# The residual taken from the tile of x and added by TensorE

### What does this kernel compute?

```python
h = _rmsnorm(x, norm_w)                       # x: 256 x 2048, float32
u = h @ w_in
...
y_a = (o_a * silu(az)) @ w_br_attn
y_r = (o_r * silu(rz)) @ w_br_ret
merged = sigmoid(ga) * y_a + sigmoid(gr) * y_r
x = x + merged @ w_out                        # w_out: 2048 x 2048
```

### Which lines change?

The transfer of `x_own` is gone. The columns of x come rolled so that the core's own 1024 columns lie first, and the rows of `w_in` and the norm's weights come in the same order. Before `uT` overwrites the tile of x, VectorE copies the core's own 64 rows of it to `res`. Each output part then begins with two matmuls of an identity with `res`, which open the accumulation in PSUM. At the end of a part VectorE copies PSUM to `out_s` where it added.

```diff
@@ loads (SP)
-                if u == GR_T_AT[0]:
-                    sp.dma_start(res[:, :], x_own).then_inc(res_loaded, 16)
@@ VectorE
                 if u == X_SPLIT_AT:
+                    nc.vector.tensor_copy(res[OWN, :, :].rearrange("p a n -> p (a n)"), x_s[OWN, 1, 0:HALF]
+                                          ).then_inc(res_ready, 1)
...
-                        dve.wait_ge(res_loaded, 16)
                         dve.wait_ge(wide_done, STEPS * W_OUT + OUT_STEPS * (part + 1))
-                        nc.vector.tensor_tensor(out_s[:, cols], wide_acc[(W_OUT + part) % 2][:, 0:OUT_NB], res[:, cols],
-                                                ALU.add).then_inc(out_ready, 1)
+                        nc.vector.tensor_copy(out_s[:, cols], wide_acc[(W_OUT + part) % 2][:, 0:OUT_NB]
+                                              ).then_inc(out_ready, 1)
@@ TensorE, out_products
                 if c == 0:
                     claim(W_OUT + part)
+
+                    pe.wait_ge(res_ready, 1)
+                    for a in range(2):
+                        nc.tensor.matmul(acc[a * CHUNK:(a + 1) * CHUNK, 0:OUT_NB], tab[OWN, OWN],
+                                         res[OWN, a, part * OUT_NB:(part + 1) * OUT_NB], start=True, stop=False)
...
-                                               start=(kt == 0), stop=(kt == KT - 1))
+                                               start=False, stop=(kt == KT - 1))
@@ host
+    own_first = [np.roll(np.arange(D), -half * HALF) for half in range(2)]
...
-        x_seen[SEQ - seen:] = x0[:seen]
+        x_seen[SEQ - seen:] = x0[:seen][:, own_first[half]]
```

More of the change, by code:

```diff
@@ L120, in __call__, with hybrid_block_kernel @@
         self.engine.wait_ge(self.sem, self.n)
-def hybrid_block_kernel(nc, x, x_own, stream, w_out, vectors, tables, decay, out):
+def hybrid_block_kernel(nc, x, stream, w_out, vectors, tables, decay, out):
     KV_AT = after_deep(D_KV)
@@ L226, in hybrid_block_kernel @@
         decay_s, o = sb("decay_s", [P, RET_COLS], o)
-        res, o = sb("res", [P, NB], o)
+        res, o = sb("res", [P, 2, NB], o)
         tab, o = sb("tab", [P, T_COLS], o)
@@ L270, in hybrid_block_kernel @@
         last_loaded, decay_loaded = [sem(f"last_loaded{k}") for k in range(OUT_KT)], sem("decay_loaded")
-        tab_loaded, vec_loaded, res_loaded = sem("tab_loaded"), sem("vec_loaded"), sem("res_loaded")
+        tab_loaded, vec_loaded, res_ready = sem("tab_loaded"), sem("vec_loaded"), sem("res_ready")
         out_ready, out_stored = sem("out_ready"), sem("out_stored")
@@ L828, in out_products @@
                 part, c = n // OUT_STEPS, n % OUT_STEPS
+                acc = wide_acc[(W_OUT + part) % 2]
                 if c == 0:
                     claim(W_OUT + part)
+                    pe.wait_ge(res_ready, 1)
+                    for a in range(2):
+                        nc.tensor.matmul(acc[a * CHUNK:(a + 1) * CHUNK, 0:OUT_NB], tab[OWN, OWN],
+                                         res[OWN, a, part * OUT_NB:(part + 1) * OUT_NB], start=True, stop=False)
                 if part == 0:
@@ L841, in out_products @@
                     for a in range(2):
-                        ins = nc.tensor.matmul(wide_acc[(W_OUT + part) % 2][a * CHUNK:(a + 1) * CHUNK, 0:OUT_NB],
+                        ins = nc.tensor.matmul(acc[a * CHUNK:(a + 1) * CHUNK, 0:OUT_NB],
                                                own_cols(W_OUT, kt), w[:, k, a, :],
-                                               start=(kt == 0), stop=(kt == KT - 1))
+                                               start=False, stop=(kt == KT - 1))
                 ins.then_inc(wide_done, 1)
@@ L1016, in given @@
         return nc.dram_tensor(name, shape, F32, kind="ExternalInput").ap()
-    x, x_own = given("x", (SEQ, D)), given("x_own", (P, NB))
+    x = given("x", (SEQ, D))
     stream = given("stream", (len(UNITS) - OUT_UNITS, P, UNIT_ELEMS))
@@ L1022, in build_program @@
     out = nc.dram_tensor("out", (P, NB), F32, kind="ExternalOutput").ap()
-    hybrid_block_kernel(nc, x, x_own, stream, w_out, vectors, tables, decay, out)
+    hybrid_block_kernel(nc, x, stream, w_out, vectors, tables, decay, out)
     return nc
@@ L1032 @@
     x0 = np.asarray(x)[0]
-    stream = weight_stream(np.asarray(w_in)[0], np.asarray(w_br_attn)[0], np.asarray(w_br_ret)[0])
+    own_first = [np.roll(np.arange(D), -half * HALF) for half in range(2)]
+    streams = [weight_stream(np.asarray(w_in)[0][order], np.asarray(w_br_attn)[0], np.asarray(w_br_ret)[0])
+               for order in own_first]
     out_halves = [out_stream(np.asarray(w_out)[0], half) for half in range(2)]
-    norm_cols = np.asarray(norm_w)[0].reshape(KT, P).T
     gn_cols = np.asarray(ret_gn_w)[0].reshape(2, STEPS, P).transpose(2, 1, 0).reshape(P, KT)
@@ L1040 @@
     sink_cols = np.repeat(np.asarray(sinks)[0][head_order()], CHUNK, axis=0)
-    vectors = np.ascontiguousarray(np.concatenate([norm_cols, gn_cols, q_col, k_col, sink_cols], axis=1))
+    vectors = []
+    for order in own_first:
+        norm_cols = np.asarray(norm_w)[0][order].reshape(KT, P).T
+        vectors.append(np.ascontiguousarray(np.concatenate([norm_cols, gn_cols, q_col, k_col, sink_cols], axis=1)))
     in_maps = []
@@ L1047 @@
         x_seen = np.zeros((SEQ, D), dtype=x0.dtype)
-        x_seen[SEQ - seen:] = x0[:seen]
+        x_seen[SEQ - seen:] = x0[:seen][:, own_first[half]]
         tables, decay = shape_constants(chunk)
-        own = x0[seen - CHUNK:seen, half * HALF:(half + 1) * HALF]
-        in_maps.append({"x": x_seen, "x_own": np.concatenate([own[:, :NB], own[:, NB:]]), "stream": stream,
-                        "w_out": out_halves[half], "vectors": vectors, "tables": tables, "decay": decay})
+        in_maps.append({"x": x_seen, "stream": streams[half],
+                        "w_out": out_halves[half], "vectors": vectors[half], "tables": tables, "decay": decay})
     results = run_bass_kernel_spmd(build_program(bacc), in_maps, core_ids=list(range(CORES))).results
```

### What did one profiled run look like?

One profiled execution on the slowest core, in us unless ns is written; L12 is line 12 of the kernel. 1 busy time (PEld: TensorE's weight loads), 2 busy tenths in 40 slices (PEclk: granted clock), 3 DMA queues, 4 the chain that ended last, 5 costly groups with the idle time before them and its releaser, 6 DMA issues.

```text
span 503.2 us, 4617 instructions; the slowest of 8 cores (498.5 to 503.2 us)
## 1 busy us (share of the span) xinstructions
PE 396.5 (79%) x1944; PEld 183.4 (36%) x1944; DVE 96.3 (19%) x175; ACT 72.0 (14%) x116; POOL 1.4 (0%) x6
## 2 busy tenths in 40 slices
PE   2489869799968969696949999988986766667576
PEld 2353243454415343342316543333323333212143
DVE  1644512452012110101004301010110020210100
ACT  1641210362011210101013201010010000000000
POOL 0000000000000000000000000000000000000000
PEclk9989979999998979799998999999999999998998
DMA  8999999999999999999999999999999999999995
GB/s 196 329 347 341 345 345 328 330 341 336 344 340 351 329 335 348 333 334 350 346 337 338 335 326 335 339 341 335 343 333 334 339 345 324 356 343 343 320 346 203
DMA packets 24212, 166.80 MB, mean 331 GB/s; under 512 B 2880, under 2 KB 3264, under 8 KB 4224
## 3 DMA queue, kind: packets, MB, share of 16 engines
q1 hardware_dynamic: 24128, 166.52, 98.1%
q0 software_dynamic: 64, 0.00, 0.0%
HBM read 166.24 MB, written 0.26 MB: 331 GB/s over the span
## 4 chain that ended last, share of the span: by engine, by line
DMA 91%; PE 5%; DVE 2%; ACT 1%; issue 1%; SPq 0%; DVEq 0%
DMA w_raw<-stream 87%; DMA w_raw<-w_out 4%; PE wide_acc L842 1%; PE wide_acc L823 1%; DVE w_lo L488 1%; PE deep_acc L775 1%; ACT w_hi L359 1%; PE deep_acc L777 1%; PE deep_acc L776 1%; ACT squares L371 0%; DVE hT_own L497 0%; SPq L310 0%; DVE hT_lo L505 0%; PE mis L745 0%; SPq L325 0%
## 5 line engine op out<-in xcount | busy, mean ns | idle before, releaser
L823 PE MATMUL wide_acc<-w_raw,hT_own 128*64 128x512 f32 x704 | 162.2, 599 | 15.1 <-DMA w_raw<-stream 15.1
L823 PEld LDWEIGHTS wide_acc<-w_raw,hT_own 128*64 128x64 f32 x704 | 46.1, 136 | 110.6 <-issue 81.1
L775 PE MATMUL deep_acc<-w_hi,hT_hi 128*128 128x512 f32 x80 | 39.0, 487 | 31.9 <-DVE w_lo L488 31.9
L488 DVE TENSOR_TENSOR w_lo<-w_raw,w_hi 128x1024 fp32r<-128x1024 f32 x24 | 28.5, 1222 | 128.3 <-ACT w_hi L359 128.1
L818 PE MATMUL wide_acc<-w_raw,uT 128*64 128x256 f32 x256 | 32.7, 399 | 17.0 <-DMA w_raw<-stream 17.0
L823 PE MATMUL wide_acc<-w_raw,grT 128*64 128x512 f32 x128 | 32.2, 632 | 16.0 <-DMA w_raw<-stream 16.0
L777 PE MATMUL deep_acc<-w_hi,hT_lo 128*128 128x512 f32 x80 | 36.7, 459 | 0.0
L776 PE MATMUL deep_acc<-w_lo,hT_hi 128*128 128x512 f32 x80 | 36.6, 458 | 0.0
L823 PE MATMUL wide_acc<-w_raw,gaT 128*64 128x512 f32 x128 | 31.0, 605 | 6.4 <-DMA w_raw<-stream 6.4
L775 PEld LDWEIGHTS deep_acc<-w_hi,hT_hi 128*128 128x128 f32 x80 | 18.8, 236 | 44.6 <-DVE w_lo L488 20.8
L359 ACT ACTIVATE w_hi<-w_raw 128x1024 fp32r<-128x1024 f32 x24 | 24.2, 1048 | 70.5 <-DMA w_raw<-stream 65.1
(11 more groups left out here) (123 smaller groups left out, 196.0 us busy)
## 6 DMA issues: line engine op xcount, KB each, us to landing
w_raw<-stream SPq DMA_DIRECT2D x148, 1024.0 KB, 9.2
w_raw<-w_out SPq DMA_DIRECT2D x7, 1024.0 KB, 9.3
x_s<-x SPq DMA_DIRECT2D x2, 512.0 KB, 6.4
x_s<-x SPq DMA_DIRECT2D x1, 1024.0 KB, 12.1
w_raw<-w_out SPq DMA_DIRECT2D x4, 256.0 KB, 7.4
res<-x_own SPq DMA_DIRECT2D x1, 256.0 KB, 9.1
out<-out_s SPq DMA_DIRECT2D x2, 128.0 KB, 4.4
tab<-tables SPq DMA_DIRECT2D x1, 146.0 KB, 4.4
```

Source lines behind the costliest of these rows:

```text
L488: nc.vector.tensor_tensor(w_lo[:, s % W_SLOTS].rearrange("p k n -> p (k n)"), w_raw[:, u % RING, e * WIDE_KT * NB:(e + 1) * WIDE_KT * NB], ...
L775: nc.tensor.matmul(dst, hT_hi[:, kt, toks], hi, start=(kt == 0), stop=False)
L823: ins = nc.tensor.matmul(acc[a * CHUNK:(a + 1) * CHUNK, :], own_cols(pair, kt), w[:, k, a, :], start=first, stop=last)
```

### How fast was the old version?

| What | Value |
|---|---|
| time, median of 3 runs | 505.02 us (504.81 to 506.11) |
| the profiled execution's own time | 504.97 us |
| its span, slowest core (core 7) | 503.2 us |
| spans of the 8 cores | 498.5 to 503.2 us |
| PE busy | 396.5 us (79%) |
| DVE busy | 96.3 us (19%) |
| ACT busy | 72.0 us (14%) |
| bytes moved by DMA | 166.80 MB, 331 GB/s over the span |
| share of the chain that ended last | DMA 91%, PE 5%, DVE 2%, ACT 1% |

### What was predicted before the run?

The weight stream was taken to bound the kernel. Removed bytes, 0.8 us, plus a shorter last step, 0.1 us, gave about 0.9 us off 505.02 us: 504.1 us, range 502.8 to 505.6 us.

### Faster or slower?

Run time stayed within half a per cent, down by 0.21%.

The changed kernel takes 503.39 us (median of 18 runs, 501.93 to 505.33), the kernel before 504.86 us on the same chip (18 runs, 503.87 to 506.11). The ratio is 0.9979, with a 95% interval of 0.997 to 0.9988. Of 504.86 us that is 1.06 us less, by the interval 0.6 to 1.5 us; the two medians themselves lie 1.47 us apart. The profiled execution after took 503.78 us and has a span of 502.0 us, on core 2; before the slowest was core 7.

The account below looks back on a forecast made before the run.

Parts of the forecast that it names:

- The price by bytes: In the weight stream: removing one 256 KB transfer saves 0.8 us at the mean 331 GB/s, despite 9.1 us to land.
- Off the path in the middle: At about half the span: VectorE's added copy of 1024 columns takes below 1.7 us and costs the kernel nothing.
- The opening matmuls: At each output part's start: four identity matmuls, some 0.5 us per part, fit while TensorE waits for weights.
- The end: In the tail: 7.09 us of matmuls stay; the last add of 0.42 us becomes a copy, perhaps 0.1 us shorter.
- The other side: Stream passes no saving on, second part's matmuls push tail 0.5 us, layout costs 1.5 us: 507.0 us; slower chance 0.09.

### Why was the prediction right?

**The main cause.** The kernel became 1.06 us faster (0.6 to 1.5) mainly because the stream of weights, which bounds it, carries 256 KB less: some 0.8 us. This was shown in both directions. Without the transfer of the residual, and with nothing else of the change, the kernel before took 503.18 us beside 504.80 us, a ratio of 0.9971 (0.995 to 0.9991) that holds the 0.9979 of the change. With the transfer issued five times it took 508.54 us, 0.9 us more for each of the four added ones. With the transfer put back into the changed kernel, the mean span of its cores, 500.57 us, was again about that of the kernel before, 500.76 us, where it was 499.88 us in the kernel before without the transfer. Between the landings of two fixed units around its place, 11 units apart, the stream took 33.81 and 33.83 us without the transfer, 34.83 and 34.65 us with one, and 37.90 us with five; so one costs 0.8 to 1.0 us in this stretch, and the mean over the five, which depends least on where the stretch is cut, is 0.81 us.

**The price by bytes.** The prediction priced the removed 0.26 MB at the mean rate of 331 GB/s, 0.8 us, although the transfer took 9.1 us to land. That was right. A unit of 1 MB takes 3.08 us of the stream (11 units in 33.83 us), and the transfer of a quarter of its bytes takes 0.81 us, so the price goes with the bytes. The 9.1 us fit a transfer that shares the DMA engines with units in flight: three of them take 3 x 3.08 = 9.2 us of the stream, and 9.2 us is what each took to land.

The Trainium skill, page "DMA: Bandwidth & Descriptors", section "Anatomy of one DMA", gives each transfer on the GpSimd path a fixed 2.0 us beside its bytes at 436 GB/s; as an estimate that would be 2.6 us for 256 KB. The same page says in "Rules for kernel authors" that the fixed setup cost overlaps with compute when a DMA is issued early and waited for late. The residual was issued and waited for in this way, by SP and not by GpSimd, and this case's traces agree: with other units in flight one more transfer costs 0.81 us, and no fixed part of microseconds is seen in it.

**Off the path in the middle.** The prediction said that the copy of 1024 columns, below 1.7 us, is paid nowhere. It took 0.69 us and delayed the split of x behind it by some 0.4 us, and that split still ended 9 us before TensorE's first matmul that reads it.

**The opening matmuls.** They were expected to take 0.5 us for each part, within TensorE's idle time. They took 0.65 us, were paid out of the waits for weights, and after those of the second part TensorE still waited 0.45 us and then 2.07 us for units.

**The end.** The prediction gave the last step 0.1 us because a copy would be shorter than an add. The size was nearly right and the reason wrong, so that this term came out by luck: both take 0.42 us from PSUM for 256 columns. The 0.08 us came from the step before it, from TensorE's last matmul to VectorE's start, which fell from 0.10 to 0.02 us in the kernel with one wait fewer ahead of it. Whether the wait or the kind of instruction made the difference was not tried. The Trainium skill, page "VectorE: DVE Perf Modes", says in the section "Why PSUM operands drop a tier" that an operand in PSUM caps a float32 instruction at the lowest rate, which the tier table of the same page gives for the add in any case; the equal times agree with that. For float32 from SBUF to SBUF the tier table has the copy at twice the add's rate. The trace is in line with it: the copy of 1024 columns took 0.69 us, and a subtraction of 1024 columns from SBUF 1.22 us on average (out<-in, partitions x elements, count, busy us, mean ns, of the kernel before):

```profile
L488 DVE TENSOR_TENSOR w_lo<-w_raw,w_hi 128x1024 fp32r<-128x1024 f32 x24 | 28.5, 1222 | 128.3 <-ACT w_hi L359 128.1
```

**The other side.** The prediction named a way to end slower: opening matmuls that push the tail back, and a rate lower by 0.3% because the inputs lie otherwise in memory. The matmuls did not push the tail, as said. Of the lower rate nothing is seen: 120 units ahead of the transfer's place took 372.20 us before and 372.25 us after, where 0.3% would be 1.1 us. The five kernels profiled spread by 1.5 us there, so a loss of a few tenths would not show. The sum was 0.8 + 0.1 = 0.9 us, and 1.06 us was measured, with 0.9 inside its interval.

**What stays open.** With the transfer put back into the changed kernel it took 504.25 us, a ratio to the kernel before of 0.9991 (0.9972 to 1.001). By the mean span of the cores it lies 0.19 us under the kernel before, with a standard error of 0.18 us. So a remainder of some tenths of a microsecond from the rest of the change, beyond the 0.08 us at the end, is neither shown nor excluded. How the price goes with the size was seen at two sizes only, 256 KB and 1 MB, and the larger ones were the units themselves.

### What carries over to other kernels?

When one DMA stream bounds a kernel and its queue waits for its own landings, price a transfer in it by its bytes at the stream's rate, not by its time to landing: 256 KB that took 9.1 us to land were worth 0.8 us. Data that is already on the chip is then cheaper to copy than to load, since the copy and the added matmuls go into idle time of engines that wait for the stream. For a difference of 0.2%, compare landings over a short stretch around the change, averaged over all cores, and learn from the stretches ahead and behind how much such a stretch scatters (here up to 0.5 us over 14 units); repeat the suspected cause several times, so that it stands out from the scatter; and compare the mean span of all cores over the runs. The time of the slowest core spreads by more than the effect.

### What was not expected of the hardware?

The step from the last matmul to VectorE's last instruction was 0.10 us where two waits and an add stand (the kernel before, with no, one or five transfers), and 0.02 us where one wait and a copy stand (the changed kernel, with and without the transfer). Which of the two, the wait or the kind of instruction, makes the difference was not tried. The tail differs between cores of one execution by more than the change: after the last big wait TensorE's part took 7.11 us on the slowest core of both traces, in 48 records, and 3.70 us in 32 records on cores whose chain ended as below, of the kernel after on core 7:

```profile
484.91 9.68 DMA w_raw<-w_out
494.60 0.04 issue
494.64 3.70 PE wide_acc L847 x32
498.34 0.02 issue
498.36 0.42 DVE out_s L738
```

There the chain enters TensorE's work one unit later. So the slowest core's page alone, compared between two runs, would mix this difference with that of the change; why the chain enters earlier on one core was not followed.
